# The forget gate on column strips early in the projection, 30 convolution taps on GpSimd, and small transfers on other queues

## The chip, the cores and the metric

The program runs on all 8 cores of one Trainium2 chip. Every core runs the same instructions on its own data; no core waits for another. The metric is device time in microseconds (us) of the slowest core, and the time of a kernel is the median of several runs.

## The reference

One inference step of a two-layer decoder, for a prompt of 512 positions and 8 requests of 4 new tokens. What the change touches lies in the first layer: the projection, of which the forget gate is eight columns, the causal convolution over 31 taps, and the attention whose scores carry the summed gate.

```python
proj = h @ w_in                                  # h = rms_norm(x)
a_in, q, k, v, fg = jnp.split(proj, [2*D_A, 2*D_A+D_B, 2*D_A+2*D_B, 2*D_A+3*D_B], axis=-1)
logf = jax.nn.log_sigmoid(fg + b_f)              # 8 heads
val, gate = jnp.split(a_in, 2, axis=-1)
glu = val * jax.nn.sigmoid(gate)
out = conv(concat([hist, glu]), conv_w) + conv_b # depthwise, 31 taps, 512 channels
y = silu(layer_norm(out))                        # the convolution's half of the mix
f = cumsum(logf)                                 # along the sequence, cached rows first
s = q @ k * scale + f[q] - f[k]                  # causal
att = softmax(s) @ v
x = x + concat([y, att]) @ w_out
x = x + relu(rms_norm(x) @ w_up)**2 @ w_down
# second layer: a gated MLP over chunks of 128 positions, then the same squared-ReLU MLP
```

## The kernel before, in words

Each core owns 64 prompt positions, and every second core two requests besides. In the first layer it projects all earlier positions again, so that 512 columns (four tiles of 128) pass through keys, values and forget gate. All weights, 90 pairs of 128 x 2048 float32, come in one order through SP's queue (`weights(p)`) into a ring of seven slots and a few extra homes; the load of a pair waits until the pair that had its slot has been used (`w_used`).

Most products are split in three: ScalarE rounds a pair to its high part (`hi_upto`), VectorE subtracts that from the raw pair to get the low part (`lo_upto`), and TensorE adds high x high, high x low and low x high (`three`). The GLU tiles (`features`), the queries and the last stages use the raw weights.

The order on each engine is written out by hand. TensorE runs warm-up products, eight GLU tiles (two channel sets of 128 each for value and gate), behind the third of them the sums of squares (`sq_sum`) that give the norm, then the forget gate: eight steps of `three` with 8 columns of `wfg` as the stationary operand and 512 moving columns. Behind it come four key tiles (`token_tile(B_K, t, ...)`), the queries, the turns of the keys (`turn_k`), four value tiles, eight score blocks, the turns and products of the softmax, the scores of the requests (`sample_scores`), the sums over the channels of the convolution (`channel_sums`), `sample_values`, and the output projection `native(B_OUT, ...)`. VectorE weaves the convolution into its other work by `taps(n)`: 124 instructions (31 taps x 4 channel sets), each one multiply and add on 128x128. It also makes the running sum of the gate and, from it, the operands `f_k` and `f_q` of the scores. GpSimd writes the constants, gathers the caches by the page table (`gather`) and issues the small stores, the loads for the second layer, and at the end the moves of the residual into `x_p`.

GpSimd has no product or sum on whole tiles before the change; its only arithmetic is `idx`, the row numbers for the gathers, on 128x4.

## Time and profile before

| | us |
|---|---|
| median of 3 runs | 371.86 (371.24 to 372.23) |
| the profiled execution | 372.09 |
| its span, core 1, the slowest | 370.3 |
| span of the other cores | 365.5 to 368.9 |
| TensorE busy in that span | 356.0 (96%) |
| VectorE, ScalarE, GpSimd busy | 216.6, 179.7, 35.2 |
| read from HBM | 102.47 MB, 280 GB/s over the span |

The span is the time from the first to the last instruction of a core; the 1.8 us between it and the execution's time lie around the program. Busy time counts instructions that run, and a matmul in fp32 leaves two records. A wait is the idle time of an engine ahead of an instruction, with the one that ended it.

### The profile page before, as it was taken

Reading aid. Unit: us, or ns where it says so; the run is one execution under the profiler, and the core shown is the slowest. Engines: PE = TensorE matmul, PEld = TensorE weight load, DVE = VectorE, ACT = ScalarE, POOL = GpSimd, SP = SyncE. Lnnn points to the kernel's source line nnn. Section 1 sums busy time; section 2 is a strip of 40 time slices with the busy share of each in tenths; the row PEclk is TensorE's granted clock in tenths of the full one; section 3 lists DMA queues with packets and bytes.
Section 4 is the critical chain, followed back from the end, with each engine's and each line's share of the span. In section 5 each row is a group of like instructions: output and inputs, shape, how many; then the busy total and the mean of one; then the engine's idle time right before and its main releaser. Section 6 shows DMA issues by size and latency. Waiting matters only on the chain.

```text
span 370.3 us, 6272 instructions; the slowest of 8 cores (365.5 to 370.3 us)
## 1 busy us (share of the span) xinstructions
PE 356.0 (96%) x2602; PEld 246.0 (66%) x2602; DVE 216.6 (58%) x372; ACT 179.7 (49%) x252; POOL 35.2 (9%) x51
## 2 busy tenths in 40 slices
PE   7679999999998999999999999999999999999995
PEld 7669688578886647888888888888774434444332
DVE  1386999997798553899886977898421001110001
ACT  2356346145367467999987767679121222010000
POOL 6000810005140000000000000060000000000000
PEclk9989999999999999999999999999999999999999
DMA  7999981664399138999999999999999999999991
GB/s 115 335 349 341 309 173 58 242 213 142 99 281 353 40 104 252 325 345 344 355 340 339 352 336 346 348 308 369 327 341 346 344 342 344 335 339 318 335 325 60
DMA packets 16973, 104.32 MB, mean 282 GB/s; under 512 B 2544, under 2 KB 3352, under 8 KB 5424
## 3 DMA queue, kind: packets, MB, share of 16 engines
q1 hardware_dynamic: 14544, 98.39, 79.8%
q0 software_dynamic: 1952, 4.83, 4.6%
q10 hardware_dynamic: 448, 0.69, 0.6%
q8 instruction: 20, 0.33, 0.4%
q14 instruction: 9, 0.07, 0.1%
HBM read 102.47 MB, written 1.14 MB: 280 GB/s over the span
## 4 chain that ended last, share of the span: by engine, by line
PE 84%; DMA 9%; SPq 2%; DVE 2%; ACT 1%; issue 1%; DVEq 0%
PE ps L541 15%; PE ps L543 15%; PE ps L542 15%; PE ps L807 14%; DMA w_raw<-in_w 9%; PE ps L813 7%; PE ps L534 4%; PE ps L796 2%; PE ps L585 2%; SPq L420 1%; PE ps L907 1%; DVE soft L1494 1%; PE ps L849 1%; PE ps L689 1%; PE ps L656 1%; PE ps L629 1%
## 5 line engine op out<-in xcount | busy, mean ns | idle before, releaser
L1310 DVE TENSOR_TENSOR w_lo<-w_raw,w_hi 128x2048 fp32r<-128x2048 f32 x44 | 98.8, 2285 | 12.4 <-ACT w_hi L1024 12.4
L1024 ACT ACTIVATE w_hi<-w_raw 128x2048 fp32r<-128x2048 f32 x44 | 82.8, 1912 | 9.1 <-PE ps L543 9.0
L541 PE MATMUL ps<-w_hi,x_hi 128*128 128x512 f32 x96 | 38.9, 405 | 0.3 <-DVE x_lo L1585 0.3
L543 PE MATMUL ps<-w_hi,x_lo 128*128 128x512 f32 x96 | 38.0, 396 | 0.0
L542 PE MATMUL ps<-w_lo,x_hi 128*128 128x512 f32 x96 | 37.9, 395 | 0.0
L1393 DVE SCALAR_TENSOR_TENSOR conv<-glu,vec,conv 128x128 f32<-128x128 f32 x120 | 33.1, 340 | 0.0
L807 PE MATMUL ps<-w_raw,a_f 128*32 128x512 f32 x256 | 30.5, 593 | 0.8 <-DMA w_raw<-in_w 0.6
L807 PE MATMUL ps<-w_raw,x_f 128*32 128x512 f32 x256 | 30.5, 594 | 0.0
L1662 DVE COPY a_f<-ps 128x384 f32<-128x384 f32 x8 | 4.1, 552 | 44.7 <-PE ps L851 44.7
L534 PE MATMUL ps<-xg,w_raw 128*128 128x158 f32 x128 | 20.6, 319 | 5.2 <-DMA w_raw<-in_w 4.8
L541 PE MATMUL ps<-w_hi,a_hi 128*128 128x512 f32 x64 | 25.6, 400 | 0.0
L541 PE MATMUL ps<-w_hi,h_hi 128*128 128x512 f32 x64 | 25.5, 399 | 0.0
L543 PE MATMUL ps<-w_hi,h_lo 128*128 128x512 f32 x64 | 25.4, 396 | 0.0
L542 PE MATMUL ps<-w_lo,h_hi 128*128 128x512 f32 x64 | 25.4, 396 | 0.0
L543 PE MATMUL ps<-w_hi,a_lo 128*128 128x512 f32 x64 | 25.3, 396 | 0.0
L542 PE MATMUL ps<-w_lo,a_hi 128*128 128x512 f32 x64 | 25.3, 395 | 0.0
L534 PEld LDWEIGHTS ps<-xg,w_raw 128*128 128x128 f32 x128 | 18.9, 203 | 6.4 <-DMA w_raw<-in_w 5.5
L1665 DVE TENSOR_TENSOR x_p<-ps,x_p 128x256 f32<-128x256 f32 x1 | 0.4, 424 | 36.5 <-PE ps L813 36.5
L541 PEld LDWEIGHTS ps<-w_hi,x_hi 128*128 128x128 f32 x96 | 18.1, 188 | 4.5 <-issue 0.7
L543 PEld LDWEIGHTS ps<-w_hi,x_lo 128*128 128x128 f32 x96 | 18.1, 188 | 4.3
L542 PEld LDWEIGHTS ps<-w_lo,x_hi 128*128 128x128 f32 x96 | 18.1, 189 | 3.9
L1278 ACT ACTIVATE relu_p<-ps,r_p 128x512 f32<-128x512 f32 x4 | 2.8, 688 | 30.3 <-PE ps L813 30.3
(264 smaller groups left out, 557.8 us busy)
## 6 DMA issues: line engine op xcount, KB each, us to landing
w_raw<-in_w SPq DMA_DIRECT2D x89, 1024.0 KB, 11.9
xT<-in_x SPq DMA_DIRECT2D x4, 512.0 KB, 10.2
cst<-in_cst SPq DMA_DIRECT2D x1, 1376.5 KB, 24.2
w_raw<-in_w SPq DMA_DIRECT2D x2, 512.0 KB, 10.5
ws<-in_ws POOLq DMA_DIRECT2D x1, 512.0 KB, 10.1
sgu_g<-in_sgu_g POOLq DMA_DIRECT2D x1, 512.0 KB, 10.8
sgu_b<-in_sgu_b POOLq DMA_DIRECT2D x1, 512.0 KB, 12.2
x<-in_xt ACTq DMA_DIRECT2D x1, 512.0 KB, 3.5
```

The lines of the kernel that those rows point to most:

```text
L534: mm = pe.matmul(out, w[:, k, :], xg[:, k, :], start=(k == 0), stop=(k == KT - 1))
L541: pe.matmul(out, hi, to_hi, start=first, stop=False)
L542: pe.matmul(out, hi, to_lo, start=False, stop=False)
L543: return pe.matmul(out, lo, to_hi, start=False, stop=last)
L585: mm = pe.matmul(ps[:, bank, :], xg[:, k, HIST:TC], raw(b)[:, G * kk:G * kk + G], start=(k == 0), stop=(k == KT - 1))
L796: mm = pe.matmul(ps[:, banks[group], :], merged[:, k, :], raw(b)[:, G * kk:G * kk + G], start=(k == 0), stop=False)
L807: pe.matmul(ps[SW * n:SW * n + SW, own, 0:len_own], x[:, k, at:at + SW], w_own(kk, n // 2), start=(k == 0), stop=(k == last), skip_group_c ...
L813: mm = pe.matmul(ps[SW * n:SW * n + SW, smp, 0:len_own // 2], x[:, k, OWN:OC], w_smp(kk, n), start=(k == 0), stop=(k == last), skip_group_ ...
L1024: act.activation(w_hi[hi_slot[m]][:, :, :], w_raw[slot[n // 2]][:, :, :], ACT.Copy).then_inc(hi_done, 2)
L1310: dve.tensor_tensor(w_lo[slot[n // 2]][:, :, :], w_raw[slot[n // 2]][:, :, :], w_hi[hi_slot[m]][:, :, :].bitcast(F32), ALU.subtract).then_ ...
L1393: it = dve.scalar_tensor_tensor(out=dst, in0=src, scalar=tap, in1=dst, op0=ALU.mult, op1=ALU.add)
L1662: dve.tensor_copy(a_f[:, k:k + 4, :], ps[:, BANK_A[g], 0:4 * OC].rearrange("p (k c) -> p k c", k=4))\
```

## The change

- **Forget gate.** It no longer has its own 24 split products behind the GLU tiles. VectorE scales `wfg` (now padded from 8 to 32 columns, 128 KB instead of 32 KB) by the norm's gains; behind the first GLU tile TensorE multiplies it raw, 32 products of 32 stationary and 128 moving columns, one 32-column strip of the array for each of the four token tiles. VectorE scales the result by the norm (four instructions on 8x128) after the first two GLU results. The rounding and splitting of `wfg` go.
- **Behind the running sum.** The seven instructions that make `f_k` and `f_q`, and the subtraction ahead of them, move from VectorE to GpSimd.
- **Convolution.** The last 15 taps of the channel sets 2 and 3 move to GpSimd, each as a product into `tap_out` and an addition into `late` (the first tap of each set is a product alone): 58 instructions, 24 of them ahead of the gathers of the key cache and 34 ahead of those of the value cache. VectorE keeps 94 taps and adds `late` at the end, behind a wait for `late_done`. Its `taps(n)` counts are cut at several places.
- **Queues.** The page table goes to SP's queue behind the second weight pair; the convolution's history goes behind that pair instead of ahead of it; the constants (`cst`) go behind the sixth pair instead of the fifth; `fold` and the ten moves of the residual are issued by ScalarE instead of GpSimd, three ahead of its second-layer GELUs and eight ahead of `gated_out(0)`.

```diff
@@ SP
             first_block(1, w_in[0])
+            weights(1)
+            sp.dma_start(pt[:, :], i["pages"].broadcast_to([P, REQ * PAGES])).then_inc(pt_in, 16)
             sp.dma_start(hist[:, :, :, :], i["hist"]).then_inc(hist_in, 16)
-            for p in range(1, BLOCKS // 2):
+            for p in range(2, BLOCKS // 2):
                 weights(p)
-                if 2 * p == B_K:
+                if 2 * p == B_K + 2:
                     sp.dma_start(cst[:, :], i["cst"]).then_inc(cst_in, 16)
@@ GpSimd
+            late_taps = [(c, w) for w in range(TAPS - LATE, TAPS) for c in (2, 3)]
+            def taps(n):
+                for _ in range(min(n, len(late_taps))):
+                    c, w = late_taps.pop(0)
+                    tap = vec[:, V_CW + TAPS * c + w:V_CW + TAPS * c + w + 1]
+                    src, dst = halves(glu[:, c, :])[:, :, w:w + OWN], halves(late[:, c - 2, :])
+                    if w == TAPS - LATE:
+                        seq.link(pool.tensor_scalar(dst, src, tap, None, ALU.mult))
+                    else:
+                        part = halves(tap_out[:, c - 2, :])
+                        seq.link(pool.tensor_scalar(part, src, tap, None, ALU.mult))
+                        it = pool.tensor_tensor(dst, dst, part, ALU.add)
+                        if late_taps:
+                            seq.link(it)
+                        else:
+                            it.then_inc(late_done, 1)
             store(o["lf"], logf[:, C0:S], kv_stored)
+            pool.wait_ge(f_summed, 1)
+            seq.link(pool.tensor_tensor(gate[:, 1, :], cst[0:H, AT["pad"]], gate[:, 0, :], ALU.subtract))
...
+            it.then_inc(f_done, 1)
             pool.wait_ge(k_hi, QT)
             store(o["k"], kn_s[:, :, :], kv_stored)
+            pool.wait_ge(f_done, 1)
+            taps(13)
             pool.wait_ge(k_turned, QT + 1)
             for n in range(REQ * PAGES):
                 gather(kc[:, n // PAGES, n % PAGES, :], i["cache_k"], n, kc_in)
+            taps(2 * LATE)
             pool.wait_ge(w_used, used(B_OUT - 1))
             for n in range(REQ * PAGES):
                 gather(vc[:, n // PAGES, n % PAGES, :], i["cache_v"], n, vc_in)
@@ TensorE
+            def forget_gate():
+                pe.wait_ge(wf_ok, 1)
+                for k in range(KT):
+                    for t in range(QT):
+                        mm = pe.matmul(ps[SW * t:SW * t + SW, 5, 0:P], wfg[:, k, :], xT[:, k, P * t:P * t + P], start=(k == 0),
+                                       stop=(k == KT - 1), skip_group_check=True)
+                mm.then_inc(fg_done, 1)
                 features(B_GLU + j, ps[:, j // 2, 256 * (j % 2):256 * (j % 2) + TC])
+                if j == 0:
+                    forget_gate()
-            for k in range(KT):
-                pe.wait_ge(hl_done, k + 1)
-                mm = three(ps[0:H, 0, :], wfg_hi[:, k, :], wfg_lo[:, k, :], h_hi[:, k, :], h_lo[:, k, :], k == 0, k == KT - 1)
-            mm.then_inc(fg_done, 1)
@@ ScalarE
             norm_x(1, B_DOWN0, 4 * GB)
+            act.wait_ge(pad_done, 2)
+            act.dma_start(fold[:, :, :], i["fold"]).then_inc(fold_in, 16)
+            for t in range(2):
+                residual(x_p[OWN * t:OWN * t + OWN, :, 0:QG], x1[OWN:P, :], QG * t, QG)
...
             hi_upto(B_SO)
+            for j in range(P // SW):
+                for r in range(REQ):
+                    at = SW * j + NQ * r
+                    residual(x_p[at:at + NQ, :, QG:XW], x1[GAP * r:GAP * r + NQ, :], P * j, P)
             gated_out(0)
@@ VectorE
+            dve.wait_ge(wfg_in, 16)
+            dve.tensor_tensor(wfg[:, :, :], wfg[:, :, :],
+                              vec[:, V_MIX[0]:V_MIX[0] + KT].rearrange("p (k a) -> p k a", a=1).broadcast_to([P, KT, SW]), ALU.mult)\
+               .then_inc(wf_ok, 1)
...
-            order = [(c + e, w) for c in (0, 2) for w in range(TAPS) for e in range(2)]
+            order = [(c + e, w) for c in (0, 2) for w in range(TAPS - (LATE if c else 0)) for e in range(2)]
...
             taps(len(order))
+            seq.wait(marks[3])
+            dve.wait_ge(late_done, 1)
+            dve.tensor_tensor(conv[:, 2:4, :], conv[:, 2:4, :], late[:, :, :], ALU.add).then_inc(conv_done, 1)
             dve.wait_ge(ss_done, 1)
```

On TensorE, from the first GLU tile to the key tiles (`wfg` is the gate's weight, `w_raw` a weight pair, `xg` the scaled input, `x128` at a row's end how many stand in a row), before:

```order
L534 MATMUL ps<-xg,w_raw_143 128x158 x14
L534 MATMUL ps<-xg,w_raw_144 128x158 x8
L596 MATMUL ps<-sq_sum,ones 128x512
L598 MATMUL ps<-ones,sq_sum 128x1 x4
L534 MATMUL ps<-xg,w_raw_144 128x158 x8
L534 MATMUL ps<-xg,w_raw_145 128x158 x16
L534 MATMUL ps<-xg,w_raw_146 128x158 x16
L541 MATMUL ps<-h_hi,wfg_hi 8x512
L542 MATMUL ps<-h_lo,wfg_hi 8x512
L543 MATMUL ps<-h_hi,wfg_lo 8x512
```

The three rows on `wfg` come eight times, and the key tiles follow. The same stretch now:

```order
L561 MATMUL ps<-xg,w_raw_143 128x158 x6
L622 MATMUL ps<-xT,wfg 32x128 x32
L561 MATMUL ps<-xg,w_raw_143 128x158 x8
L561 MATMUL ps<-xg,w_raw_144 128x158 x8
L634 MATMUL ps<-sq_sum,ones 128x512
L636 MATMUL ps<-ones,sq_sum 128x1 x4
L561 MATMUL ps<-xg,w_raw_144 128x158 x8
L561 MATMUL ps<-xg,w_raw_145 128x158 x16
L561 MATMUL ps<-xg,w_raw_146 128x158 x16
L568 MATMUL ps<-w_hi_49,h_hi 128x512
```

The gate now stands between the first and the second GLU tile, and the first key tile follows the last GLU tile at once.

On GpSimd, from the store of the gate to the loads for the second layer, before:

```order
L445 DMA out_lf<-logf 8x128
L445 DMA out_k<-kn_s 128x512
L465 DMA kc<-in_cache_k,idx 128x512 x4
L465 DMA vc<-in_cache_v,idx 128x512 x4
L445 DMA out_v<-v_nat 128x512
L490 DMA ws<-in_ws 128x1024
```

The first part of that stretch now, as far as the first of the taps (the last two rows repeat):

```order
L451 DMA out_lf<-logf 8x128
L504 TENSOR_TENSOR gate<-cst,gate 8x512
L505 CAST f_k<-gate 8x512
L506 TENSOR_TENSOR f_k<-gate,f_k 8x512
L507 CAST fq_hi<-gate 8x128
L508 TENSOR_TENSOR fq_lo<-gate,fq_hi 8x128
L511 TENSOR_TENSOR f_q<-cst,fq_hi 8x1024
L511 TENSOR_TENSOR f_q<-cst,fq_lo 8x1024
L451 DMA out_k<-kn_s 128x512
L487 TENSOR_SCALAR late<-glu,vec 128x128 x2
L490 TENSOR_SCALAR tap_out<-glu,vec 128x128
L491 TENSOR_TENSOR late<-late,tap_out 128x128
```

Eleven pairs of the last two kinds stand ahead of the four gathers of `kc`, seventeen more between these and the gathers of `vc`, the store of `v` and the loads of `ws`.

On VectorE, behind the gate's logarithm, before (L1445 and L1448 are the mask and the running sum):

```order
L1445 SCALAR_TENSOR_TENSOR gate<-cst,logf 8x512
L1448 SCALAR_TENSOR_TENSOR gate<-ones,gate 8x512
L1449 TENSOR_TENSOR gate<-cst,gate 8x512
L1450 CAST f_k<-gate 8x512
L1451 TENSOR_TENSOR f_k<-gate,f_k 8x512
L1452 CAST fq_hi<-gate 8x128
L1453 TENSOR_TENSOR fq_lo<-gate,fq_hi 8x128
L1456 TENSOR_TENSOR f_q<-cst,fq_hi 8x1024
L1456 TENSOR_TENSOR f_q<-cst,fq_lo 8x1024
L1415 TENSOR_REDUCE k_sum<-k_sq 128x8
L1393 SCALAR_TENSOR_TENSOR conv<-glu,vec,conv 128x128 x4
L1421 TENSOR_TENSOR k_tok<-ps,k_r 128x512
```

And now:

```order
L1490 SCALAR_TENSOR_TENSOR gate<-cst,logf 8x512
L1493 SCALAR_TENSOR_TENSOR gate<-ones,gate 8x512
L1463 TENSOR_REDUCE k_sum<-k_sq 128x8
L1437 SCALAR_TENSOR_TENSOR conv<-glu,vec,conv 128x128 x4
L1469 TENSOR_TENSOR k_tok<-ps,k_r 128x512
L1437 SCALAR_TENSOR_TENSOR conv<-glu,vec,conv 128x128 x4
```

The sums of the first key tile follow the running sum directly, and fewer taps stand between the key tiles.

## Rows read from the trace of the kernel before

**Rows 1.** Windows, core 1: busy per engine, clock, DMA share, GB/s.

```profile
132.00:146.00 14.00, 13.68 (x49) 8.12 (x49) 5.94 (x17) 7.59 (x14) 0.00 (x0) 1.00 0.54 164
146.00:361.00 215.00, 214.36 (x1802) 139.47 (x1801) 109.93 (x101) 107.37 (x121) 7.40 (x14) 1.00 0.99 338
```

**Rows 2.** Waits of TensorE: us in total, times, longest.

```profile
PE ps L534 <- DMA w_raw<-in_w: 4.8, 3, 2.1
PE ps L807 <- DMA w_raw<-in_w: 0.6, 1, 0.6
```

**Rows 3.** Timeline of TensorE, GLU to first key tile: start, us, instruction, [idle].

```profile
18.87 2.42 PE L534 MATMUL ps<-xg,w_raw 128*128 128x158 f32 x16 [1.93 <-DMA w_raw<-in_w]
23.40 4.05 PE L534 MATMUL ps<-xg,w_raw 128*128 128x158 f32 x16 [2.11 <-DMA w_raw<-in_w]
...
39.74 0.50 PE L541 MATMUL ps<-h_hi,wfg_hi 128*8 128x512 f32 x1
...
45.38 0.40 PE L541 MATMUL ps<-w_hi,h_hi 128*128 128x512 f32 x1
```

**Rows 4.** The tile wfg: its issue (us) and its time to landing.

```profile
L428 SPq DMA_DIRECT2D wfg<-in_wfg x1: 768/768/768, 7.4 to 7.4; - x1
...
DMA to landing us min/median/max: 9.3/9.3/9.3
```

**Rows 5.** Lines of TensorE by form: busy us, mean ns of one.

```profile
L813 PE MATMUL ps<-w_raw,g_f 128*32 128x128 f32 x128 | 5.3, 273 | 0.0
```

**Rows 6.** Timeline of VectorE, core 1, six places.

```profile
36.38 2.35 DVE L1306 TENSOR_TENSOR w_lo<-w_raw,w_hi 128x1024 fp32r<-128x1024 f32 x2
...
40.52 2.35 DVE L1306 TENSOR_TENSOR w_lo<-w_raw,w_hi 128x1024 fp32r<-128x1024 f32 x2
...
51.13 0.68 DVE L1449 TENSOR_TENSOR gate<-cst,gate 8x512 f32<-8x512 f32 x1
...
54.78 1.22 DVE L1456 TENSOR_TENSOR f_q<-cst,fq_lo 8x1024 fp32r<-8x1024 f32 x1
...
73.54 0.67 DVE L1421 TENSOR_TENSOR k_tok<-ps,k_r 128x512 f32<-128x512 f32 x1
...
112.12 3.23 DVE L1393 SCALAR_TENSOR_TENSOR conv<-glu,vec,conv 128x128 f32<-128x128 f32 x12
```

**Rows 7.** Timeline of TensorE, the turns of the keys.

```profile
75.04 1.94 PE L629 MATMUL ps<-cst,k_tok 128*128 128x128 f32 x16
```

**Rows 8.** Timeline of GpSimd, core 1.

```profile
3.48 0.52 POOL L452 MEMSET f_k<- 128x512 f32 x1
4.07 0.95 POOL L452 MEMSET qz_hi<- 128x1024 f32 x1
...
36.57 2.47 POOL L462 TENSOR_SCALAR idx<-pt,cst 128x4 int32<-128x4 int32 x1 [29.02 <-DMA cst<-in_cst]
...
82.24 0.60 POOL L445 DMA_DIRECT2D out_k<-kn_s  x1 [32.26 <-ACT kn_hi L1100]
```

**Rows 9.** Timeline of GpSimd, core 6: the same idx.

```profile
35.26 0.26 POOL L462 TENSOR_SCALAR idx<-pt,cst 128x4 int32<-128x4 int32 x1 [27.46 <-DMA cst<-in_cst]
```

**Rows 10.** Timeline of GpSimd, core 0: idx beside VectorE's taps.

```profile
35.08 0.45 POOL L462 TENSOR_SCALAR idx<-pt,cst 128x4 int32<-128x4 int32 x1 [27.52 <-DMA cst<-in_cst]
```

**Rows 11.** The tile kc on core 1: ns min/median/max, first and last issue.

```profile
L465 POOL DMA_INDIRECT kc<-in_cache_k,idx x4: 946/1016/1793, 83.3 to 87.9; - x4
```

**Rows 12.** The tile kc on core 4: issue to landing.

```profile
DMA to landing us min/median/max: 3.4/3.6/4.3
```

**Rows 13.** The tile vc on core 1: issue to landing.

```profile
DMA to landing us min/median/max: 9.8/10.9/11.3
```

**Rows 14.** Timeline of TensorE: the channel sums, and sample_values.

```profile
123.24 1.16 PE L758 MATMUL ps<-conv,ones 128*128 128x128 f32 x8
...
127.89 1.07 PE L742 MATMUL ps<-v_nat,pT_s 128*64 128x512 f32 x2
```

**Rows 15.** Timeline of ScalarE: gated_out(0) in the second layer.

```profile
263.01 0.38 ACT L1253 ACTIVATE g_f<-ps 128x256 f32<-128x256 f32 x1 [4.15 <-PE ps L946]
```

More of the change, by code:

```diff
@@ L83 @@
 AHEAD = 8
+LATE = 15
 WARM, FILL = 29, 7
@@ L210, in build @@
         soft = sb("soft", [P, 3, H + 1])
[L211 to L213 removed]
+        wfg = sb("wfg", [P, KT, SW])
         row_eps = sb("row_eps", [P, QT + 1])
@@ L225, in build @@
         lf_new = sb("lf_new", [P, RQ])
+        zone_o = where[0]
         own = sb("own", [RQ, H * HD])
+        late = sb("late", [P, 2, P], at=zone_o)
+        tap_out = sb("tap_out", [P, 2, P], at=zone_o + 8 * P)
         where[0] = zone_end
@@ L476, in _ @@
             store(o["lf"], logf[:, C0:S], kv_stored)
+            pool.wait_ge(f_summed, 1)
+            seq.link(pool.tensor_tensor(gate[:, 1, :], cst[0:H, AT["pad"]], gate[:, 0, :], ALU.subtract))
+            seq.link(pool.tensor_copy(f_k[0:H, :], gate[:, 1, :]))
+            pool.tensor_tensor(f_k[64:64 + H, :], gate[:, 1, :], f_k[0:H, :].bitcast(F32), ALU.subtract)
+            seq.link(pool.tensor_copy(fq_hi[:, :], gate[:, 0, C0:S]))
+            seq.link(pool.tensor_tensor(fq_lo[:, :], gate[:, 0, C0:S], fq_hi[:, :].bitcast(F32), ALU.subtract))
+            one_hot = ident_of(H).rearrange("p (h a) -> p h a", a=1).broadcast_to([H, H, P])
+            for row, part in ((32, fq_hi[:, :].bitcast(F32)), (96, fq_lo[:, :])):
+                it = pool.tensor_tensor(f_q[row:row + H, :, :], one_hot,
+                                        part.rearrange("p (a q) -> p a q", a=1).broadcast_to([H, H, P]), ALU.mult)
+            it.then_inc(f_done, 1)
             pool.wait_ge(k_hi, QT)
             store(o["k"], kn_s[:, :, :], kv_stored)
+            pool.wait_ge(f_done, 1)
+            taps(13)
             pool.wait_ge(k_turned, QT + 1)
@@ L1401, in _ @@
             glu_out(1)
+            for t in range(QT):
+                rows, c = slice(SW * t, SW * t + H), slice(P * t, P * t + P)
+                it = dve.tensor_tensor(gate[:, 1, c], ps[rows, 5, 0:P], r_b[rows, c], ALU.mult)
+            it.then_inc(fg_scaled, 1)
             glu_half(0)
-            taps(6)
+            taps(2)
+            lo_upto(B_K + 2)
             glu_out(2)
-            lo_upto(B_K + 2)
             taps(4)
@@ L1431, in keys_lo @@
                                          op0=ALU.mult, op1=ALU.subtract).then_inc(k_lo, 1)
-            dve.wait_ge(fg_done, 1)
-            dve.tensor_tensor(gate[:, 1, :], ps[0:H, 0, :], r_b[0:H, :], ALU.mult).then_inc(fg_scaled, 1)
-            taps(6)
             dve.wait_ge(fg_read, 1)
@@ L1447, in _ @@
             one_row = ones[0:H, 0:1].broadcast_to([H, S])
[L1448 to L1460 removed]
+            dve.tensor_tensor_scan(gate[:, 0, :], one_row, gate[:, 1, :], 0.0, ALU.mult, ALU.add).then_inc(f_summed, 1)
+            for t, (first, then, block) in enumerate(((4, 4, B_Q), (4, 4, B_V + 2), (4, 4, B_V + 4), (4, 12, B_V + 4))):
                 sum_heads(t)
@@ L1473, in _ @@
             keys_lo(3)
-            taps(6)
+            taps(8)
             dve.wait_ge(k_hi, QT + 1)
@@ L1487, in _ @@
             lo_upto(B_OUT + GB + 2)
-            taps(9)
+            taps(6)
             lo_upto(B_OUT + GB + 4)
-            taps(3)
+            taps(2)
             def softmax_max(n):
@@ L1797 @@
               "fold": folds(),
-              "wfg": tiles(inputs["w_in_ab"][0][:, 2 * DA + 3 * H * HD:], KT),
+              "wfg": tiles(np.pad(inputs["w_in_ab"][0][:, 2 * DA + 3 * H * HD:], ((0, 0), (0, SW - H))), KT),
               "sgu_g": np.ascontiguousarray(inputs["sgu_ln_g"]), "sgu_b": np.ascontiguousarray(inputs["sgu_ln_b"])}
```

52 lines of the change are left out of this document (13 added, 39 removed).

## The prediction

> **What bounds the kernel now.** I read the windows first, to see which resource is full in which stage; then the waits of TensorE, to see who ends them; then the timelines at the places that the change touches. From 146 to 361 us TensorE is busy in 214.36 of 215 us and the DMA engines have a share of 0.99 [rows 1]: both are full, and a microsecond is saved there only if products or bytes go, which the change does not do. The last weight pairs arrive just as TensorE wants them, since it waits for one only at the end, 0.6 us [rows 2]. In the 14 us before 146 the DMA share is 0.54 [rows 1], because loads wait there until TensorE has used up what is in their slots. So the full stretch begins when TensorE reaches it: what TensorE gains ahead of 146 us moves the loads and the end alike, and what it loses there moves them back. Ahead of it TensorE is the path too. It waits 4.8 us for weights in the GLU stage [rows 2], and those waits are the two holes that the change uses.
>
> **The gate.** The old gate lies on the path between the last GLU tile and the first key tile, from 39.74 to 45.38 [rows 3]: 24 products, 5.64 us, 0.235 each. The new one has 32 products of 32 stationary columns on four strips. The nearest row is 64 products of that shape (two records each) in 5.3 us [rows 5], 0.083 each, so 32 x 0.083 = 2.65 us. When can it start? `wfg` landed 9.3 us after its issue at 7.4 [rows 4], at 16.7; 96 KB more at 338 GB/s [rows 1] make 17.0. VectorE's scaling on 128x256 takes 0.4: a tap on 128 columns takes 3.23 / 12 = 0.27 and a split on 1024 takes 2.35 / 2 = 1.18 [rows 6], so 256 lie a seventh of the way. Products from 17.4 to 20.05, then the second GLU tile, 2.42 us [rows 3], to 22.5. The third waits for its weights until 23.40 [rows 3], and these come no later, as 120 KB of history leave the queue ahead of them for the 96 KB. So the new gate lies in the holes with 0.9 us to spare, and costs nothing; without the holes it would cost 2.65. Gain: **5.6 us**, bounds 3.0 and 5.6.
>
> **What is late next.** Three things must come 5.6 us earlier. First, the low parts for the first key tile. It takes its blocks every 6 x 0.235 = 1.41 us, from 39.74 now, so the third at 42.6 and the fourth at 44.0. VectorE had them at 41.7 and 42.9 [rows 6]. The change puts four small scalings ahead of the splits (about 1.1 us at a tap's 0.27) but takes two taps and the constants' 1.4 MB from in front of the pair. I take no loss; the bound is 1 us.
>
> Second, the normed keys. The fourth is ready at 73.54 + 0.67 = 74.2, and its turn begins three quarters into the 1.94 us from 75.04 [rows 7], at 76.5: 2.3 us of slack, so VectorE must be 3.3 us faster there. It loses the seven instructions from 51.13 to 56.0, 4.9 us [rows 6], and 16 of 54 taps, 16 x 0.27 = 4.3, and gets about 0.9 more for the gate: 8.3 us less. 5.0 us are left, which cover GpSimd's disturbing it. I take nothing, bound 2.
>
> Third, GpSimd. Its 58 tap instructions start behind the store of `k`, at 82.24 + 0.60 [rows 8] - 5.6 = 77.2. The trace has no such instruction. The least that GpSimd's arithmetic takes there is 0.26, for 4 columns [rows 9]. Fills take 0.95 for 1024 columns and 0.52 for 512, 0.84 ns a column, 0.11 us for 128, and the next one starts 0.07 behind [rows 8]. A product reads one tile: 0.26 + 0.11 + 0.07 = 0.44. An addition reads two: 0.55. These are estimates. From below, a fill on 128 columns with what lies around it would be 0.25; from above, the row on core 1 has 2.47 for the same 4 columns [rows 8]. I take 0.44 and 0.55, nearest to the row that nothing disturbed. That row of 0.26 becomes 0.45 on core 0, where taps run on VectorE [rows 10], 0.19 more. VectorE still has 42 taps (11 us) and two splits (4.6) in the some 40 us in question, so about 0.4 of GpSimd's instructions meet one: 58 x 0.4 x 0.19 = 4.4 us.
>
> The sum: 24 instructions (2 x 0.44 + 11 x 0.99) 11.8; the four gathers of keys, from 83.3 to 87.9 + 1.0 [rows 11], 5.6; 34 instructions (17 x 0.99) 16.8; disturbance 4.4. 77.2 + 38.6 = 115.8 for the last tap. VectorE's addition of 256 columns, 0.4, makes 116.2, and the channel sums want it at 123.24 - 5.6 = 117.6 [rows 14]: in time by 1.4. The gathers of values stand behind the taps now. The last of four is issued 3.7 later and lands 3.6 behind that if the DMA engines are free [rows 12], 11.3 if they are full [rows 13]. They are free here, since this is ahead of the full stretch. So the values land at 115.8 + 0.3 + 3.7 + 3.6 = 123.4, and `sample_values` wants them at 127.89 - 5.6 = 122.3 [rows 14]. TensorE waits **1.1 us**; bounds 0 (no disturbance) and 8.8 (full engines). VectorE's own loss to GpSimd on the way to the softmax maxima I put at **0.5**, bounds 0 and 2. Taking the 30 taps from VectorE gives back nothing more, as nobody waits for it at the end of that stage.
>
> The Trainium skill's GPSIMD Engine Reference, 3.1 Elementwise, gives 2.6 cycles a column at 1.2 GHz for two inputs, which as an estimate is 0.28 us for 128 columns where my sum has 0.22; 28 additions would then end 1.7 us later and the time would be 369.7. No row of before can show which is right.
>
> **The other queues** cost nothing: page table, history and constants are wanted long after they land. ScalarE issues eight moves ahead of `gated_out(0)`; at the 0.60 of a store from GpSimd [rows 8] they fill 4.8 us, where ScalarE sat idle for 4.15 [rows 15]. Bound 0.7, taken as 0.
>
> **The sum.** 372.09 for the profiled execution - 5.6 + 1.1 + 0.5 = 368.1. The median of the runs lies 0.23 under that execution, 371.86, so I say 368.0 (rounded), a gain of 3.9.
>
> **Rivals.**
>
> *All of it covered.* GpSimd is not disturbed, the last tap is done at 111.4, the values land at 119 and nobody waits: 371.86 - 5.6 = 366.3. For it speaks the DMA engines' idle time; against it core 0's row.
>
> *GpSimd eats the gain.* The values' wait takes all 5.6 us when the last tap ends at 120.3, so (120.3 - 77.2 - 5.6) / 58 = 0.65 us an instruction. My sum has 28.6 / 58 = 0.49 undisturbed and 0.57 with the disturbance. Around 0.65 the time is 371 to 372.5. That is only 0.08 away.
>
> *The two engines exclude each other: slower.* On core 1 GpSimd's `idx` began at 36.57 and ended at 39.04 [rows 8], while VectorE's two splits ran from 36.38 to 38.73 [rows 6]: 0.26 us of work stood until the splits were through, and did not get in between them. If every tap, split and softmax scaling on VectorE stops GpSimd so, then 42 x 0.27 + 2 x 2.3 + 8 x 0.5 = 20 us lie against it. With half of that met, the last tap ends at 121.3, the values land at 128.9, TensorE waits 6.6 and the time is 372.9; with all of it, 16.5 and 382.8. It decides from 0.65 us an instruction on; I put it at 376. For it speaks core 1, against it core 0, where `idx` got in between taps within 0.2 us. The Trainium skill's SBUF — State Buffer, Who interferes with whom, says so as a rule: a VectorE instruction with two inputs in SBUF and a GpSimd instruction that reads SBUF take one port in turn, and whoever comes second stands still until the other ends. By that rule, the trace agrees on core 1 that GpSimd waits; whether VectorE waits in its turn no run here shows.
>
> *The gate does not leave the path.* If the products start late or the third GLU tile's weights land early, 2.65 us stay on the path, and the time is 371.86 - 3.0 + 1.6 = 370.5. Against it stand the 1.93 and 2.11 us of waits [rows 3].
>
> **How the numbers follow.** Forecast 0.38, all covered 0.22, gate on the path 0.05: faster by over 0.3%, about what a measurement can tell from no change (1.1 us), 0.65. GpSimd eats the gain 0.15: the same. Exclusion 0.20: slower. The likeliest is 368.0. The range runs from 366.0, just under the covered case, to 374.0, which takes in the eaten gain and the near part of the exclusion and leaves out its far part.
>
> **What would show it.** The first key tile starts at about 39.8, and no wait stands ahead of the third GLU tile but that for its weights. GpSimd's pairs start to start show 1.0 to 1.2 us; the last addition ends near 116. A wait of about 1 us stands ahead of `sample_values`, with the gathers as its cause, and none ahead of the channel sums or the turns of the keys. The full stretch begins 4 us earlier. I am wrong if GpSimd's instructions take over 0.65 us from one to the next, if VectorE's taps grow beyond 0.27 and the turns wait for them, or if the key tiles wait for low parts.

## The result, and the profile after

| | before | after |
|---|---|---|
| median of the runs, us | 371.84 | 382.47 |
| ratio | | 1.0277 (95% interval 1.0237 to 1.0317) |
| span of the slowest core | 370.3 (core 1) | 380.7 (core 0) |
| spans of the other cores | 365.5 to 368.9 | 375.5 to 380.3 |
| TensorE, VectorE, GpSimd busy | 356.0, 216.6, 35.2 | 354.0, 211.5, 72.5 |

The kernel became slower by 2.8%, where 368.0, faster by 1%, was forecast; 382.47 lies outside the range of 366.0 to 374.0. One run of the changed kernel (419.61), and all runs of e9 to e11 below with those of the kernel before beside them, fell on a disturbed chip with a lower clock, and no number of theirs is compared.

Core 0 is the slowest after, so here are four places on core 0 of the kernel before (timeline of TensorE: start, us, instruction; `...` stands for rows left out): the queries, the first page turn of the key cache, `sample_values`, and the output projection.

```profile
63.94 7.03 PE L585 MATMUL ps<-w_raw,xg 128*128 128x512 f32 x16
...
106.26 1.04 PE L702 MATMUL ps<-cst,kc 128*128 128x128 f32 x8
...
126.06 1.07 PE L742 MATMUL ps<-v_nat,pT_s 128*64 128x512 f32 x2
127.06 1.91 PE L746 MATMUL ps<-vc,pT_s 128*32 128x512 f32 x8
...
129.93 3.70 PE L796 MATMUL ps<-w_raw,merged 128*128 128x512 f32 x8
```

The waits of TensorE after, core 0 (us in total, times, longest), beside [rows 2]:

```profile
PE ps L733 <- DMA kc<-in_cache_k,idx: 8.8, 1, 8.8
PE ps L773 <- DMA vc<-in_cache_v,idx: 6.7, 1, 6.7
PE ps L561 <- DMA w_raw<-in_w: 1.5, 1, 1.5
```

The timeline of TensorE after, core 0, beside [rows 3, 7, 14]:

```profile
15.34 1.95 PE L622 MATMUL ps<-xT,wfg 128*32 128x128 f32 x64 [0.47 <-DVE wfg L1377]
17.22 2.42 PE L561 MATMUL ps<-xg,w_raw 128*128 128x158 f32 x16
21.10 2.42 PE L561 MATMUL ps<-xg,w_raw 128*128 128x158 f32 x16 [1.46 <-DMA w_raw<-in_w]
...
68.01 0.63 PE L662 MATMUL ps<-cst,k_tok 128*128 128x128 f32 x4 [0.95 <-DVE k_tok L1469]
...
110.31 1.97 PE L733 MATMUL ps<-cst,kc 128*128 128x128 f32 x8 [8.79 <-DMA kc<-in_cache_k,idx]
...
124.50 1.16 PE L789 MATMUL ps<-conv,ones 128*128 128x128 f32 x8 [0.85 <-DVE conv L1568]
...
135.89 1.94 PE L773 MATMUL ps<-v_nat,pT_s 128*64 128x512 f32 x2 [6.67 <-DMA vc<-in_cache_v,idx]
137.76 3.52 PE L777 MATMUL ps<-vc,pT_s 128*32 128x512 f32 x8
...
142.23 3.70 PE L827 MATMUL ps<-w_raw,merged 128*128 128x512 f32 x8
```

The gate works as meant: the queries start at 58.38 instead of 63.94, 5.6 us earlier, and the scores are still 4.9 us ahead. Then come two waits for gathers, and the projection starts 12.3 us later than before. GpSimd (timeline, core 0, beside [rows 8, 11]) shows why; L490 is the product of a tap, L491 its addition:

```profile
52.28 1.89 POOL L511 TENSOR_TENSOR f_q<-cst,fq_hi 8x1024 fp32r<-8x1024 f32 x1
54.23 1.89 POOL L511 TENSOR_TENSOR f_q<-cst,fq_lo 8x1024 fp32r<-8x1024 f32 x1
75.36 0.61 POOL L451 DMA_DIRECT2D out_k<-kn_s  x1 [19.24 <-ACT kn_hi L1129]
76.06 1.31 POOL L487 TENSOR_SCALAR late<-glu,vec 128x128 f32<-128x128 f32 x2
...
82.22 0.71 POOL L490 TENSOR_SCALAR tap_out<-glu,vec 128x128 f32<-128x128 f32 x1
83.01 2.53 POOL L491 TENSOR_TENSOR late<-late,tap_out 128x128 f32<-128x128 f32 x1
...
97.38 1.08 POOL L470 DMA_INDIRECT kc<-in_cache_k,idx  x1 [0.60 <-POOL late L491]
...
122.78 0.60 POOL L490 TENSOR_SCALAR tap_out<-glu,vec 128x128 f32<-128x128 f32 x1
123.46 0.45 POOL L491 TENSOR_TENSOR late<-late,tap_out 128x128 f32<-128x128 f32 x1
124.07 1.28 POOL L470 DMA_INDIRECT vc<-in_cache_v,idx  x1 [0.15 <-issue]
...
128.21 2.70 POOL L470 DMA_INDIRECT vc<-in_cache_v,idx  x1 [0.30 <-issue]
```

A product takes 0.60 and the next instruction starts 0.69 behind its start (122.78 to 123.46); an addition takes 0.45, and 0.55 to the next. 24 instructions fill 76.06 to 96.78, 34 fill 102.27 to 123.91: 42.4 us. The gathers of keys and values stand behind them. On VectorE (core 0, beside [rows 6]) four taps took 4.73 us beside the two `f_q`, and a split ran beside the addition of 2.53:

```profile
51.54 4.73 DVE L1437 SCALAR_TENSOR_TENSOR conv<-glu,vec,conv 128x128 f32<-128x128 f32 x4
...
82.94 2.29 DVE L1351 TENSOR_TENSOR w_lo<-w_raw,w_hi 128x2048 fp32r<-128x2048 f32 x1
```

The windows (core 0, columns as in [rows 1]: busy per engine, granted clock, DMA share, GB/s) show DMA engines that are full when the keys are gathered and idle afterwards, and TensorE's granted clock of 0.67 and 0.68 as the mean of the two stretches with the waits:

```profile
90.00:100.00 10.00, 10.00 (x51) 8.34 (x50) 8.54 (x21) 4.59 (x12) 8.11 (x11) 1.00 1.00 288
100.00:110.00 10.00, 1.52 (x10) 1.14 (x8) 7.61 (x22) 2.81 (x7) 8.62 (x14) 0.67 0.73 233
110.00:127.00 17.00, 15.84 (x130) 12.08 (x132) 3.46 (x12) 8.37 (x14) 14.24 (x26) 0.89 0.05 16
127.00:143.00 16.00, 9.15 (x51) 3.72 (x46) 4.72 (x10) 6.66 (x14) 5.84 (x6) 0.68 0.66 198
158.00:372.00 214.00, 213.02 (x1800) 138.12 (x1802) 108.29 (x98) 105.78 (x121) 0.56 (x2) 1.00 0.99 338
```

The full stretch is as full as in [rows 1] and 12 us later. The tile `kc` after, beside [rows 11, 12]:

```profile
L470 POOL DMA_INDIRECT kc<-in_cache_k,idx x4: 942/962/1079, 97.4 to 101.3; - x4
...
DMA to landing us min/median/max: 4.7/6.3/9.0
```

**The sum on core 0.** Without a wait `sample_values` would have begun at 126.06 - 4.9 = 121.2. It began at 135.89, 14.7 later. It and the products with `vc` then took 5.32 us to the next work (135.89 to 141.21) instead of 2.85 at the full clock, 2.5 more. 14.7 + 2.5 - 4.9 = 12.3. The wait for `kc` lies inside the 14.7: it is not added, because the values were later still. Of the 13.6 us by which core 0's span grew, 1.3 are left, and one row in the second layer makes most of them (timelines of TensorE and ScalarE, core 0; the change put `fold` and the first two moves of the residual there):

```profile
272.70 0.50 PE L568 MATMUL ps<-w_hi,x_hi 128*128 128x512 f32 x1 [0.98 <-DVE w_lo L1351]
```
```profile
257.50 1.40 ACTq L1268 DMA_DIRECT2D x_p<-x  x2
259.08 1.92 ACT L1055 ACTIVATE w_hi<-w_raw 128x2048 fp32r<-128x2048 f32 x1 [1.76 <-issue]
```

ScalarE stands idle for 1.76 us over its three DMA issues before it rounds the next pair, VectorE's low parts follow that, and TensorE waits 0.98 for them. The same wait stands on all eight cores of the changed kernel, e1, e4 to e6, e8 and e12 to e16, which have the new queues; in the kernel before, e2, e3 and e7 it is 0.42 at most.

### The profile page after: what moved, and what is told of

It is laid out like the page before. It is cut to its first block, busy times and chain, and to the rows that moved or that the text cites. A ratio compares the mean times of both kernels' runs of the same rounds, so it can differ in the third digit from the quotient of the medians.

```text
span 380.7 us, 6383 instructions; the slowest of 8 cores (375.5 to 380.7 us)
## 1 busy us (share of the span) xinstructions
PE 354.0 (93%) x2642; PEld 244.5 (64%) x2642; DVE 211.5 (56%) x339; ACT 179.8 (47%) x251; POOL 72.5 (19%) x104
## 4 chain that ended last, share of the span: by engine, by line
PE 59%; DMA 14%; POOL 12%; DVE 7%; issue 4%; ACT 2%; SPq 1%; DVEq 0%; ACTq 0%; POOLq 0%
PE ps L838 17%; DMA w_raw<-in_w 12%; PE ps L568 9%; PE ps L570 8%; PE ps L569 8%; PE ps L844 8%; POOL tap_out L490 5%; POOL late L491 5%; DVE conv L1437 3%; DVE w_lo L1351 2%; DMA vc<-in_cache_v,idx 2%; PE ps L827 2%; PE ps L561 1%; POOL kc L470 1%; PE ps L938 1%
## 5 line engine op out<-in xcount | busy, mean ns | idle before, releaser
L1437 DVE SCALAR_TENSOR_TENSOR conv<-glu,vec,conv 128x128 f32<-128x128 f32 x90 | 31.0, 405 | 0.0
L561 PE MATMUL ps<-xg,w_raw 128*128 128x158 f32 x128 | 18.9, 301 | 2.7 <-DMA w_raw<-in_w 1.5
L561 PEld LDWEIGHTS ps<-xg,w_raw 128*128 128x128 f32 x128 | 17.5, 189 | 3.6 <-DMA w_raw<-in_w 1.9
L490 POOL TENSOR_SCALAR tap_out<-glu,vec 128x128 f32<-128x128 f32 x28 | 18.6, 663 | 2.7
```

Source lines behind the costliest of these rows:

```text
L490: seq.link(pool.tensor_scalar(part, src, tap, None, ALU.mult))
L561: mm = pe.matmul(out, w[:, k, :], xg[:, k, :], start=(k == 0), stop=(k == KT - 1))
L1437: it = dve.scalar_tensor_tensor(out=dst, in0=src, scalar=tap, in1=dst, op0=ALU.mult, op1=ALU.add)
```

## The experiments

All ratios are to the kernel before, run beside it on the same chip (371.5 to 371.6 us, and 375.4 beside e15 and e16).

| | median us | ratio (95% interval) |
|---|---|---|
| e1 taps back on VectorE | 368.36 | 0.9905 (0.9874 to 0.9936) |
| e2 gate on strips alone | 371.30 | 0.9980 (0.9960 to 1.0001) |
| e3 taps on GpSimd alone | 388.81 | 1.0439 (1.0384 to 1.0494) |
| e4 keys gathered first | 380.28 | 1.0230 (1.0163 to 1.0297) |
| e5 as e1, ten taps later | 366.82 | 0.9883 (0.9854 to 0.9912) |
| e6 as e5, `f_k`, `f_q` on VectorE | 366.48 | 0.9871 (0.9837 to 0.9905) |
| e7 as e5, old queues | 368.31 | 0.9919 (0.9889 to 0.9949) |
| e8 24 instructions in GpSimd's idle time | 368.85 | 0.9925 (0.9898 to 0.9951) |
| e12 half of the taps | 367.40 | 0.9904 (0.9874 to 0.9934) |
| e13 VectorE's taps left out | 377.10 | 1.0125 (1.0093 to 1.0157) |
| e14 as e6, half of the taps in the idle time | 368.88 | 0.9928 (0.9902 to 0.9955) |
| e15 product from two tiles | 377.10 | 1.0050 (1.0021 to 1.0079) |
| e16 product from one stretch | 385.39 | 1.0301 (1.0210 to 1.0392) |

**Which part loses: e1, e2, e3.** The theory: the gate gains its 5.6, and GpSimd's taps lose some 16.

```diff
@@ e1: the changed kernel, GpSimd
-            taps(13)
-            taps(2 * LATE)
@@ e1: VectorE makes all 124 taps, the ten not placed elsewhere behind the fourth key tile
-            for t, (first, then, block) in enumerate(((4, 4, B_Q), (4, 4, B_V + 2), (4, 4, B_V + 4), (4, 12, B_V + 4))):
+            for t, (first, then, block) in enumerate(((4, 4, B_Q), (4, 4, B_V + 2), (4, 4, B_V + 4), (4, 22, B_V + 4))):
@@ e2: the kernel before, TensorE, with VectorE's scaling and counts as in e1
+                if j == 0:
+                    forget_gate()
@@ e3: the kernel before, GpSimd, with VectorE's 94 taps and its late addition
+            taps(13)
             pool.wait_ge(k_turned, QT + 1)
...
+            taps(2 * LATE)
             pool.wait_ge(w_used, used(B_OUT - 1))
```

> All 124 taps are VectorE's again; the gate on strips, the seven instructions behind the running sum on GpSimd and the other queues stay. Theory (GpSimd's taps hold up the gathers behind them in its queue): the waits for kc (8.8 us) and vc (6.7) and the low clock behind them go, the gate's gain of 5.6 stays, less up to 1 us for the wait ahead of the fourth turn of the keys, so 366.2 to 367.2. Rival (the new queues, or GpSimd's work behind the running sum, cost time in their own right): 369 or more, with a wait that was not there before.

> The kernel before with the gate on strips alone, and the same numbers of taps between VectorE's other work as in e1_taps_back; the work behind the running sum is VectorE's, and the queues are as before. Theory: 366.2, the 5.64 us of the old gate, if no turn of the keys waits; up to 368 if VectorE with that work on it is late for the turns. Rival (the gate gains only its 3.0, since the strips do not fit into the holes): 368.8.

> The kernel before with the 30 taps on GpSimd alone. Theory: GpSimd starts them behind the store of k as in the changed kernel, but that store comes some 6.8 us later without the gate's gain, so all that hangs on GpSimd comes 6.8 us later too: the page turn near 117, the products of the values near 143, the time 386 to 391. Rival (the loss comes from the taps meeting other work that the gate brought forward): 371.8 plus the 16 lost in the changed kernel at most, so 380 to 384, or less.

Measured: 368.36 for e1, 1.2 above what was expected, 371.30 for e2, and 388.81 for e3. e3 settles the loss: the taps alone cost 4.4%. Timeline of TensorE, core 5 of e3, its slowest, with the same two waits:

```profile
113.75 1.97 PE L731 MATMUL ps<-cst,kc 128*128 128x128 f32 x8 [5.80 <-DMA kc<-in_cache_k,idx]
...
140.93 1.94 PE L771 MATMUL ps<-v_nat,pT_s 128*64 128x512 f32 x2 [6.38 <-DMA vc<-in_cache_v,idx]
```

Its time is in the range given, its page turn and `sample_values` came 3.3 and 2.1 us earlier than said. e2 was a surprise: almost nothing is gained. On core 0 its third GLU tile starts at 21.97, 0.9 later than before, and TensorE's timeline shows where most of the rest went:

```profile
40.76 0.50 PE L567 MATMUL ps<-w_hi,h_hi 128*128 128x512 f32 x1 [1.05 <-DVE w_lo L1334]
...
69.84 0.63 PE L661 MATMUL ps<-cst,k_tok 128*128 128x128 f32 x4 [0.62 <-DVE k_tok L1456]
...
78.17 0.63 PE L661 MATMUL ps<-cst,q_tok 128*128 128x128 f32 x4 [2.08 <-DVE kn_lo L1464]
```

These are 3.75 us of waits for VectorE, of which the 2.08 is this experiment's own: the 22 taps stand ahead of the keys' low parts, in e1 too. A time won on TensorE has to be won on VectorE as well.

**What the change is worth without the taps: e5, e6, e7.** e5 is e1 with 12 taps in that place, so that 14 instead of 4 are left for the end of the stage. e6 puts the work behind the running sum back on VectorE; e7 puts the small transfers back.

```diff
@@ e5: e1, VectorE
-            for t, (first, then, block) in enumerate(((4, 4, B_Q), (4, 4, B_V + 2), (4, 4, B_V + 4), (4, 22, B_V + 4))):
+            for t, (first, then, block) in enumerate(((4, 4, B_Q), (4, 4, B_V + 2), (4, 4, B_V + 4), (4, 12, B_V + 4))):
@@ e6: e5, from GpSimd back to VectorE, and so on to f_q
-            seq.link(pool.tensor_tensor(gate[:, 1, :], cst[0:H, AT["pad"]], gate[:, 0, :], ALU.subtract))
+            seq.link(dve.tensor_tensor(gate[:, 1, :], cst[0:H, AT["pad"]], gate[:, 0, :], ALU.subtract))
@@ e7: e5, SP (hist, fold and the residual's moves likewise)
-                if 2 * p == B_K + 2:
+                if 2 * p == B_K:
```

> As e1_taps_back, but ten of VectorE's taps go from behind the fourth key tile (22 there in e1, 12 here as in the changed kernel) to the end of the stage. Theory: what held e1 back was VectorE's low parts of the keys, behind those 22 taps, with 2.1 us of wait ahead of the turn of the queries and a low clock for some 2 us behind it; both go, the wait of about 1 us ahead of the fourth turn stays: 366.2 to 367.2. Rival (the ten taps are late for the channel sums instead, 10 x 0.27 us): 368.

> e5_taps_back_late with the seven instructions behind the running sum on VectorE again. Theory: those on GpSimd stop VectorE (four taps and a split took 3.4 us longer beside them in e1, 3.6 in the changed kernel); on VectorE they cost 4.9 us, so the fourth turn of the keys comes some 1.5 us later than in e5 and the four taps take 1.13 us again: 1 to 1.5 us above e5. Rival (GpSimd did not stop VectorE, the long taps have another cause): they stay long, and the time is 4 us or more above e5.

> e5_taps_back_late with page table, history, constants, fold and residual moves in the queues of the kernel before. Theory: the constants and the history in front of the weights hold up the third GLU tile and the low parts for the first key tile, as in e2_gate_only (tile 0.9 us later, a wait of 1.05 instead of 0.47 for the low parts): 1 to 1.5 us above e5. Rival (the queues are worth nothing, as the prediction took them): same as e5 within 0.3 us.

e5 came out as its theory had it, 366.82. e6 was expected 1 to 1.5 above it and is the same (366.48): the four taps take their 1.13 again, as said, but that gives back all that the work costs VectorE. Timelines of VectorE and TensorE, core 0 of e6; its wait ahead of the fourth turn is 0.30, where e5 has 1.95 (on core 1 it is 1.6, where e5 has 1.2; the means of the eight cores are 0.7 and 0.9):

```profile
53.32 1.13 DVE L1424 SCALAR_TENSOR_TENSOR conv<-glu,vec,conv 128x128 f32<-128x128 f32 x4
```
```profile
66.19 0.63 PE L649 MATMUL ps<-cst,k_tok 128*128 128x128 f32 x4 [0.30 <-DVE k_tok L1456]
```

So GpSimd's instructions did stop VectorE. e7 is 1.5 us above e5 in the medians; the intervals overlap, so on balance the queues are worth about that, or less. Its trace shows two effects against each other. The queries begin at 60.9 in the mean of its eight cores, at 57.7 in e5 (before: 64.6), so the moved loads are worth some 3 us there; and the 0.98 us of wait in the second layer, which e5 has on every core, is gone in e7. No run has the early loads without the later moves; by these rows it would be about 1 us faster than e5, an estimate. e6 has the lowest time, 4.8 us (0.0129 x 371.6) under the kernel before, but it can't be told from e5.

**Place or amount: e4, e8, e12.** e4 takes away the first wait by gathering the keys ahead of all taps. e8 leaves everything where it is, but starts the first 24 instructions in the 19.24 us in which GpSimd waited for the store of `k`. e12 has half of the taps in the old place.

```diff
@@ e4: the changed kernel, GpSimd, ahead of the gathers of the keys
-            taps(13)
@@ e8: the changed kernel, GpSimd
+            pool.wait_ge(f_done, 1)
+            taps(13)
             pool.wait_ge(k_hi, QT)
             store(o["k"], kn_s[:, :, :], kv_stored)
-            pool.wait_ge(f_done, 1)
-            taps(13)
@@ e12: the changed kernel
-LATE = 15
+LATE = 7
-            taps(13)
+            taps(6)
```

> The changed kernel with the gathers of the key cache ahead of all 58 tap instructions. Theory (it is GpSimd's total time that decides): the keys land before TensorE wants them and the 8.8 us of wait go, but the last tap ends near 124 as before; TensorE waits some 6 us for the taps ahead of the channel sums instead and some 6 for the values, 378 to 382. Rival (the place of the gathers is what costs): the 8.8 us come back, 372 to 374.

> The changed kernel with the first 24 tap instructions ahead of the store of k, where GpSimd stood idle for 19 us, instead of behind it. Theory (GpSimd's total time up to the gathers decides): 24 instructions of 0.86 us from 56 to 77, the gathers of the keys some 20 us earlier, so no wait for kc; the other 34 end near 105 to 110, ahead of the channel sums, and the values come in time: all 16 us are back, less what the taps cost VectorE ahead of the turns of the keys (0 to 3 us): 366 to 370. Rival (not the queue but the two engines' stopping each other is the cost): VectorE is late by the same 6 to 10 us ahead of the turns, 373 or more.

> The changed kernel with 14 instead of 30 taps on GpSimd, in the same places: 10 instructions ahead of the gathers of the keys and 16 ahead of those of the values; VectorE makes the other 110. Theory (the taps cost nothing until the gathers behind them come later than TensorE wants them): 10 x 0.86 = 8.6 us bring the gathers of the keys to 85 to 90, landing by 95 to 99, and 16 more end near 102, so the values land near 113 where 122 would do; no wait is left, and the time is that of e5_taps_back_late, 366 to 367.5. Rival (each tap on GpSimd costs its share of the 16 us lost): 14 of 30, 374.

> The kernel of e9_half_the_taps once more, as the runs beside e9 were all disturbed. Theory (no loss until the gathers come later than TensorE wants them): as e5_taps_back_late, 366 to 367.5, ratio 0.985 to 0.990, no wait for kc or vc. Rival (a loss in proportion to the taps): 374, ratio 1.006.

e4: 380.28, as its theory said. The wait for `kc` is gone, and TensorE stands as long at the channel sums (core 0):

```profile
124.88 2.07 PE L788 MATMUL ps<-conv,ones 128*128 128x128 f32 x8 [8.79 <-DVE conv L1567]
```

e8: 368.85, where the changed kernel has 382.47. All 58 instructions are still there; GpSimd's first starts at 54.45, the keys are gathered from 77.69, the last addition ends at 108.9, and no wait for a gather is left. What remains is VectorE, stopped ahead of the turns (timelines of GpSimd and TensorE, core 0):

```profile
54.45 1.42 POOL L487 TENSOR_SCALAR late<-glu,vec 128x128 f32<-128x128 f32 x2
...
77.69 1.04 POOL L470 DMA_INDIRECT kc<-in_cache_k,idx  x1 [0.42 <-issue]
...
108.47 0.46 POOL L491 TENSOR_TENSOR late<-late,tap_out 128x128 f32<-128x128 f32 x1
```
```profile
67.99 0.94 PE L662 MATMUL ps<-cst,k_tok 128*128 128x128 f32 x4 [2.94 <-DVE k_tok L1469]
```

e12: 367.40, with 0.62 us of wait for `kc`. Half of the taps lose nothing that can be told from e5: it is a threshold, not a price for each tap.

**GpSimd's own price, or the two engines stopping each other: e13, e15, e16.** e13 leaves out VectorE's taps; e15 and e16 ask why a product, which reads one tile, takes longer than an addition, which reads two.

```diff
@@ e13: the changed kernel, VectorE's taps (all but the first of each set, and the last of set 1, left out)
+                    if 0 < w and (c, w) != (1, TAPS - 1):
+                        continue
@@ e15: the changed kernel, GpSimd
-                        seq.link(pool.tensor_scalar(part, src, tap, None, ALU.mult))
+                        row = tap.rearrange("p (s a) -> p s a", s=1).broadcast_to([P, 2, OWN])
+                        seq.link(pool.tensor_tensor(part, src, row, ALU.mult))
@@ e16: the changed kernel, GpSimd
-                        seq.link(pool.tensor_scalar(part, src, tap, None, ALU.mult))
+                        seq.link(pool.tensor_scalar(tap_out[:, c - 2, :], glu[:, c, w:w + P], tap, None, ALU.mult))
```

> The changed kernel without VectorE's own taps but the first of each channel set and one more: 89 of its 94 are left out (the convolution is incomplete), and all else stays in its place. Theory (GpSimd's own price, 0.69 + 0.55 us a pair, is the loss, and VectorE's taps add little to it): GpSimd's 58 instructions still take 36 us and some 4 for the two splits that they meet; the waits for keys and values shrink by 2 to 4 us together, and the fourth turn no longer waits: 377 to 380. Rival (the two engines' stopping each other is the loss): GpSimd runs 6 us or more faster ahead of the gathers of the keys, and the time is 372 or less.

> The kernel of e10_no_vector_taps once more (89 of VectorE's 94 taps left out, so the convolution is incomplete), in undisturbed runs. Theory (GpSimd's own price is the loss): 375 to 380, ratio 1.008 to 1.022, and the waits for kc and vc still stand there. Rival (the engines' stopping each other is the loss): 372 or less, ratio 1.00 or less.

> The changed kernel, but GpSimd's 28 products read the tap as a second tile (the column repeated 128 times) instead of as a number for each partition. Theory A (the form with a number for each partition is what makes a product dearer than an addition): a product takes 0.45 us as an addition does, 0.15 less, so 28 x 0.15 = 4 us of GpSimd's 42 go, and the time falls by about that, to 378 to 379. Theory B (the source is what makes it dear: two stretches of 64 columns with a gap): it stays at 0.60 or more, and the time at 381 to 383.

> The changed kernel, but the 28 products read 128 columns in one stretch instead of two stretches of 64, which are other columns, so the taps of the second stretch are wrong. Theory A (the form with a number for each partition is dear): the product stays at 0.60 us, the time at 381 to 383. Theory B (the two stretches are dear): it falls to 0.45 or less, the time to 378 to 379.

e13: 377.10, within its theory. Timeline of GpSimd, core 0: the first 24 instructions fill 70.39 to 89.22, 18.8 us instead of 20.7, and the additions that meet a split still take 2.3. They start 5.7 us earlier, because VectorE with so much less to do is done with the keys earlier. That start, and not a faster GpSimd, makes most of what e13 gains: the waits shrink to 5.2 for the keys and 1.5 for the values, by more than the 2 to 4 us expected.

```profile
81.33 2.26 POOL L491 TENSOR_TENSOR late<-late,tap_out 128x128 f32<-128x128 f32 x1
...
89.49 1.08 POOL L470 DMA_INDIRECT kc<-in_cache_k,idx  x1 [0.28 <-POOL late L491]
```

The group of the products on GpSimd, core 1 (busy us, mean ns of one), in e15 and then in e16:

```profile
L491 POOL TENSOR_TENSOR tap_out<-glu,vec 128x128 f32<-128x128 f32 x28 | 12.9, 462 | 2.1
```
```profile
L490 POOL TENSOR_SCALAR tap_out<-glu,vec 128x128 f32<-128x128 f32 x28 | 18.6, 664 | 2.7
```

Read from two tiles the product takes 0.40 undisturbed and 0.46 in the mean; from one stretch of columns, in the old form, it stays at 0.60. So the form with a number for each partition is the dear one, not the source. e16's 385.39 lies above both of its ranges, but beside a kernel before that took 375.4 on that chip; its ratio, 1.0301, is the changed kernel's 1.0277 within the intervals. The 5.7 us less on GpSimd in e15 are worth more than that: the ratio falls from 1.0277 to 1.0050, about 8 us, and on core 1, its slowest, no wait for the values is left, only 4.0 for the keys and 3.7 ahead of the fourth turn.

**Do taps on GpSimd pay where they fit: e14.** It is e6 with 14 taps on GpSimd.

```diff
@@ e14: e6, GpSimd
+            taps(2 * LATE)
             pool.wait_ge(k_hi, QT)
             store(o["k"], kn_s[:, :, :], kv_stored)
```

> As e6_f_on_vector (gate on strips, new queues, VectorE makes the operands behind the running sum), with 14 taps on GpSimd, all of them in its idle time ahead of the store of k. Theory: 26 instructions of 0.62 to 0.86 us from 47 to 63 to 70 end before the store (73.5 in e6), so no gather is late; VectorE has 16 taps less at the end, where nobody waits for it, and is stopped for 1 to 2 us ahead of the turns: same as e6 within 0.3%, or up to 1 us above it, 366.3 to 367.6. Rival (taps on GpSimd pay where GpSimd is idle): 365.5 or less.

> The kernel of e11_f_back_in_hole once more, in undisturbed runs. Theory: as e6_f_on_vector within 0.3%, or up to 1 us above it, 366.3 to 367.6. Rival (taps on GpSimd pay where GpSimd is idle): 365.5 or less.

368.88, some 2 us above e6 and more than the theory allowed, though the two intervals just touch. No gather is late, but the two engines stop each other all along: the fourth turn waits 1.9 to 3.2 us on the eight cores, where e6 has 0 to 1.8. Timelines of GpSimd, VectorE and TensorE, core 0: a product through a split, four taps 1.52 instead of 1.13, and 1.97 of wait ahead of the fourth turn instead of 0.30.

```profile
62.61 2.73 POOL L490 TENSOR_SCALAR tap_out<-glu,vec 128x128 f32<-128x128 f32 x1
```
```profile
52.67 1.52 DVE L1424 SCALAR_TENSOR_TENSOR conv<-glu,vec,conv 128x128 f32<-128x128 f32 x4
```
```profile
68.94 0.63 PE L649 MATMUL ps<-cst,k_tok 128*128 128x128 f32 x4 [1.97 <-DVE k_tok L1456]
```

## Why the prediction was wrong

**What bounds the kernel: right.** The full stretch moved as a whole by what TensorE lost ahead of it.

**The gate: right on core 0, 5.6 us at the queries, and only together with the new queues.** The 32 products took 1.95 us where 2.65 was taken, and the second and third GLU tiles start at 17.22 and 21.10, where core 0 before had 17.13 and 21.09. In the mean of the eight cores the queries come 6.8 us earlier (64.6 to 57.8), on core 1, from whose rows the 5.6 was reckoned, 10.4 (67.87 to 57.43), because the two waits of [rows 3] are gone there. With the old queues (e7) the mean is 3.7. The prediction had the moved history as a condition of this step and the moved constants as one of the low parts, so the mechanism holds; that just 5.6 comes out on core 0 is in part luck. e6 is 4.8 us faster than the kernel before.

**The low parts and the turns: nearly right.** In the changed kernel the fourth turn waits 0.95, where nothing was taken with a bound of 2. The 5.0 us of cover went mostly to one place: four taps beside `f_q`, 3.6 us. The scores are 4.9 us ahead where the queries were 5.6: 0.7 lost on VectorE's account, where 0.5 was taken. e2 shows that the cover was needed.

**GpSimd: the step that failed is "A product reads one tile: 0.26 + 0.11 + 0.07 = 0.44".** It is 0.69 from start to start. The addition was right at 0.55, and 0.45 of it is busy time. With the 0.28 us of work that the prediction estimated from the Trainium skill's GPSIMD Engine Reference, 3.1 Elementwise, in place of its own 0.22, the addition would have been 0.61, so the later end of 1.7 us did not come. The product was reckoned from what it reads, and e15 shows that its form sets its price: as a product of two tiles it takes 0.40, 0.48 from start to start, near the 0.44. The landing of the values on core 0, against the prediction's 123.4:

| | taken | measured | difference |
|---|---|---|---|
| start of the taps | 77.2 | 76.06 | -1.1 |
| 58 instructions without disturbance | 28.6 | 28 x 1.24 + 2 x 0.69 = 36.1 | +7.5 |
| disturbance | 4.4 | 42.4 - 36.1 = 6.3 | +1.9 |
| gathers of the keys | 5.6 | 5.5 | -0.1 |
| last tap to values in place | 7.6 | 12.0 | +4.4 |

Together 12.6 (12.5 before rounding), so 135.9. In the last row the fourth gather began 4.3 behind the last tap, where 4.0 was taken, and took 7.7 from there, where 3.6 was; 2.70 of these are its own issue. The prediction called the DMA engines free there because the full stretch was still ahead. That did not follow: their share was 0.92 from 131 to 136, and in the trace before it was 0.98 from 100 to 104 on core 1, where the gathers of [rows 13] were issued. On top come 2.5 us at a granted clock of 0.50 (135.9 to 139.0) behind the wait, for which the sum had no term.

How much of the miss hangs on the product, e15 shows: with products near the price taken, the time is still 0.5% above the kernel before, where 1% below was forecast. So about 8 of the 14 us that were missed go with the product, and the rest lies in the other rows of the table and in what follows.

**A consumer was not named.** The prediction counted what the gathers of the keys cost GpSimd, and not who waits for them. By its own terms (4.6 from the first issue to the last, [rows 11]) they would have been in place at 77.2 + 11.8 + 1.8 + 4.6 + 3.6 = 99.0, and the page turn wanted them at 106.26 - 5.6 = 100.7: with 1.7 us to spare. They were 8.8 us late. This wait and the next do not add up, as e4 shows: without the first, TensorE stands at the next for as long.

**The rival with the right outcome had part of the mechanism.** "The two engines exclude each other" was to decide from 0.65 us an instruction; measured are 42.4 / 58 = 0.73. But 36.1 / 58 = 0.62 of these is GpSimd's own price. Without any exclusion, by the prediction's own terms, the last tap would have ended at 77.2 + 36.1 + 5.6 = 118.9 and TensorE would have waited 118.9 + 7.6 - 122.3 = 4.2 of the 5.6 us. That this rival's far case, 382.8, lies beside the measured 382.47 is luck: it has 20 us of standing still, and 6.3 were measured. What exclusion there is sits where that rival put it, at the splits: two additions of 2.5 us make 4.1 of the 6.3. The Trainium skill's SBUF — State Buffer, Who interferes with whom, by which the one that comes second stands still until the other's instruction ends, is borne out in both directions by the trace: GpSimd stood through splits, and VectorE's four taps (51.54 to 56.27) ended only behind the second `f_q`, which ended at 56.12. e13 sets the share of the disturbance: with 89 of VectorE's taps gone (89 x 0.27 = 24 us of work) GpSimd's instructions take 40.6 us instead of 42.4, and the kernel is still slower than before.

**The other queues: taken as 0, which they are not.** The moved loads are worth some 3 us at the queries (e7 against e5), which the prediction had inside the steps of the gate and of the low parts. The eight moves ahead of `gated_out(0)` cost nothing, as taken: they are through at 274.83, and ScalarE waits for TensorE until 274.94. The three DMA issues ahead of the GELUs, which the prediction did not look at, cost the 0.98 us of wait shown above.

## What to carry to other kernels

Work that goes to an idle engine is not free if a DMA that somebody waits for is issued behind it on the same engine: name every consumer behind it, and put the work ahead of a wait that the engine has anyway (by the ratios e8 got 13 of the 15 us back so) or leave it where it was (e6). Where a sum turns on the price of an instruction that the profile does not show, and its break-even lies within a third of the estimate, that price is the thing to measure first, in the very form that the kernel uses. A gain on TensorE holds only where VectorE, which feeds it, becomes as much earlier. An engine that takes over DMA issues needs the same look as one that takes over sums: three of them kept ScalarE idle for 1.76 us and cost TensorE 0.98 on every core.
